# Interleaving gate scatter and row gathers, six row buffers, and one store of 384 columns a key

## The chip, the cores and the metric

The kernel runs on one core of one Trainium2 chip. The metric is the device time of one execution in microseconds (us). The engines are TensorE (PE, matmuls; PEld its weight loads), VectorE (DVE), ScalarE (ACT), GpSimd (POOL) and SyncE (SP, which here only issues DMAs). POOL issues the indirect DMAs, and those run on a queue of their own (q0); SP's DMAs are on q1.

## The reference, cut to what matters

Two transformer blocks follow each other, on 512 tokens of width 1024. The change lies in the second half of the first block, the retrieval over 128 x 128 single-neuron experts:

```
def peer(xn, wq, subkeys, u, v):
    ...
        e = i1 * N_KEYS + i2
        g = jax.nn.softmax(c_top, axis=-1)
        ue = jnp.take(u, e, axis=0)
        ve = jnp.take(v, e, axis=0)
        act = jax.nn.gelu(jnp.einsum('thkd,td->thk', ue, xb).astype(jnp.float32), approximate=False)
        return jnp.einsum('thk,thkd->td', (g * act).astype(xb.dtype), ve)
```

Each token picks 8 heads x 16 = 128 experts (slots). For each it needs the activation of that expert's row of u, the gate g, and the expert's row of v. The retention and attention before it and the whole second block after it are not touched.

## The kernel before, in words

The 512 tokens are four tiles of 128. The kernel treats them in different ways. For **tile 0** ("first") the activations of all experts are computed in a sweep over u and stored to `first_units_scratch`; then, per slot, one indirect DMA fetches the 128 tokens' activations (`fetch_unit`, L1476, 4 bytes a token) and one fetches their rows of v (`fetch_row`, L1482, 4 KB a token) into a row buffer, and DVE adds row times activation times gate to x (`add_row`, L1753). **Tile 1** ("second") is done in the same way, but later. **Tiles 2 and 3** are dense: their activations for all experts are multiplied by a gate matrix and by v in matmuls. The gate matrix of tile 2 ("added") is built by 128 indirect DMAs that add one gate a token into `gates_scratch` (`add_gates`, L1463); that of tile 3 ("built") is built by matmuls on one-hot tiles.

In order of time:

- **Sweep** (about 380 to 600 us): 32 steps of 4 keys, PE at L1637, ACT's Gelu at L1652, then a store. Beside it DVE chooses the experts of the tiles, one tile after the other (`choose_vector`), and ACT does one small Exp a tile for it (L1300). `pieces_in_sweep` spreads these pieces over the 32 steps.
- **Hidden** (about 600 to 1237 us): for j in 128 keys, SP loads 512 KB of u, ACT and DVE split it into a high and a low part (L1712, L1741), PE does 24 matmuls on the 384 tokens of tiles 1 to 3 (L1690), ACT applies Gelu (L1727), and SP stores the result: 256 columns (tiles 2 and 3) to `hidden_scratch`, 128 columns (tile 1) to `units_scratch`. DVE runs in order: in turn j it splits key j+2, does one piece of background work (the one-hot tiles, `make_hot`, and the sums of the built gates), and then the additions of tile 0's rows that are due: `first_rows_by(j)` of them, spread between turn `FIRST_ADD` and turn `LAST_ADD`.
- **Combine** (about 1237 to 1692 us): 64 steps of two keys, with the v rows loaded by SP (1 MB a step) and, every second step, the group of 4 keys of `gate_in`, `gate_built` and `hidden_in`; PE at L332 to L334. Beside it tile 1's rows go the way of tile 0's (L1846, L1853, L1973).
- **Second block** (to the end).

POOL runs in order too: `clear_gates`, `join_first`, `add_gates` (all 128 scatters, with a wait after every 16 for those before), `first_rows_pool` (8 units ahead, then a unit and a row in turn; a row waits until its buffer, one of `FIRST_ROWS` = 3, is free), `combine_pool`.

Of the kernel before, what the change touches and what calls it, by code (L numbers as in the profile page):

```python
# [5 lines left out]
F32 = mybir.dt.float32  # L6
# [4 lines left out]
ALU = mybir.AluOpType  # L11
# [3 lines left out]
P = 128  # L15
T = 512
D = 1024
# [10 lines left out]
PEER_HEADS, PEER_TOPK, N_KEYS = 8, 16, 128  # L28
# [990 lines left out]
TD = DENSE * P  # L1019
# [4 lines left out]
FIRST_ROWS = 3  # L1024
# [5 lines left out]
HOT = 16  # L1030
# [28 lines left out]
FIRST_ADD, LAST_ADD = 18, 118  # L1059
# [8 lines left out]
def pieces_in_sweep(q):  # L1068
    return CHOSEN_EARLY * (q + 1) // SWEEPS - CHOSEN_EARLY * q // SWEEPS
# [11 lines left out]
def stored(m, j):  # L1081

    return m.s.hidden_stored[j % OUTS], 32 * (j // OUTS + 1)
# [11 lines left out]
class Peer:  # L1095
    def __init__(self, m, keep):
# [45 lines left out]
        self.first_row = [region.tensor("first_row0", [P, D], F32)]  # L1142
        small_at = region.at
# [13 lines left out]
        self.first_row += [streaming.tensor(f"first_row{i}", [P, D], F32) for i in range(1, FIRST_ROWS)]  # L1157
# [236 lines left out]
def place(m, keep, p, t):  # L1394


    dve, s = m.dve, m.s
    v = dve.engine
    key1, key2, gate = (p.picked[:, i, :] for i in range(3))
    first, both = (tile[:, :] for tile in p.place_value)  # L1400
    dve.wait_ge(s.picked, t + 1)
    if t == ADDED:
        dve.step(v.tensor_tensor(p.place_square[:, :], keep.ident[:, :], keep.counting[:, :], ALU.mult))
        dve.settle()
        dve.step(v.tensor_reduce(p.token[:, 0:1], p.place_square[:, :], AX_X, ALU.add))
# [4 lines left out]
    of_key1, of_key2, of_token = {ADDED: (N_KEYS * P, P, 0), FIRST: (1, P, 1), SECOND: (P, P * P, 0)}[t]  # L1410
# [43 lines left out]
def add_gates(m, p):  # L1454
    pool, s = m.pool, m.s
    gates = m.dram["gates"].rearrange("a j t -> (a j t)").rearrange("(n a) -> n a", a=1)
    pool.wait_ge(s.gates_cleared, 16 * CLEARINGS)
    pool.wait_ge(s.gates_placed, 1)
    for head in range(PEER_HEADS):
        if head:  # L1460
            pool.wait_ge(s.gates_added, 16 * PEER_TOPK * head)
        for i in range(head * PEER_TOPK, (head + 1) * PEER_TOPK):
            pool.engine.indirect_dma_start(gates, bass.IndirectOffsetOnAxis(p.slot_place[ADDED][:, i:i + 1], 0), p.slot_gate[ADDED][:, i:i + 1], None,  # L1463
                                           compute_op=ALU.add).then_inc(s.gates_added, 16)


def first_rows_pool(m, p):
    pool, s = m.pool, m.s
    units = m.dram["first_units"].rearrange("t j a -> (t j a)").rearrange("(n a) -> n a", a=1)
    values = m.dram["peer_v"].rearrange("a b d -> (a b) d")  # L1470

# [12 lines left out]

    pool.wait_ge(s.gates_placed, 2)
# [5 lines left out]
    for i in range(HK):  # L1491
        if i + UNITS < HK:
            fetch_unit(i + UNITS)
        fetch_row(i)

# [132 lines left out]
def sweep_tensor(m, keep, p, background):  # L1628
    pe, s = m.pe, m.s
    pe.wait_ge(s.first_joined, 1)  # L1630
    for q in range(SWEEPS):
# [8 lines left out]
        for _ in range(BATCH * pieces_in_sweep(q)):  # L1640
            next(background, None)


def sweep_scalar(m, keep, p, background, hidden):
    act, s = m.act, m.s
    for q in range(SWEEPS):
# [7 lines left out]
        for _ in range(pieces_in_sweep(q)):  # L1654
            next(background, None)
# [11 lines left out]
def hidden_sync(m, keep, p, following):  # L1667
    sp, s = m.sp, m.s
    for j in range(N_KEYS):
# [3 lines left out]
        sp.engine.dma_start(m.dram["hidden"][:, j, :], p.hidden[j % OUTS][:, P:TU]).then_inc(s.hidden_stored[j % OUTS], 16)  # L1673
        sp.engine.dma_start(m.dram["units"][j], p.hidden[j % OUTS][:, 0:P]).then_inc(s.hidden_stored[j % OUTS], 16)
# [110 lines left out]
def combine_sync(m, keep, p):  # L1785
    sp, s = m.sp, m.s

    def load_gated(g):
# [8 lines left out]
        sp.engine.dma_start(p.hidden_in[at][:, :, :], m.dram["hidden"][:, keys, :]).then_inc(s.hidden_arrived[at], 16)  # L1797
# [38 lines left out]
def combine_pool(m, p):  # L1836

    pool, s = m.pool, m.s
    units = m.dram["units"].rearrange("j p t -> (j p t)").rearrange("(n a) -> n a", a=1)
# [18 lines left out]
    pool.wait_ge(s.gates_built, P // TWO)  # L1858
    for i in range(3):
        fetch_row(i)  # L1860
# [1244 lines left out]
def program(nc, dram):  # L3105
    dram["gates"] = nc.dram_tensor("gates_scratch", [P, N_KEYS, TA], F32).ap()
    dram["gates_built"] = nc.dram_tensor("built_scratch", [P, N_KEYS, P], F32).ap()
    dram["hidden"] = nc.dram_tensor("hidden_scratch", [P, N_KEYS, TD], F32).ap()
    dram["units"] = nc.dram_tensor("units_scratch", [N_KEYS, P, P], F32).ap()
# [14 lines left out]
    add_gates(m, p)  # L3124
    first_rows_pool(m, p)
# [55 lines left out]
```

## Time and profile before

| | us |
|---|---|
| runs shown | 2042.24, 2042.73, 2052.4 (median 2042.73) |
| the profiled execution, its own time | 2054.4 |
| its span, first to last instruction | 2053.1 |
| PE busy | 1884.6 (92%) |
| DVE busy | 1333.9 (65%) |
| POOL busy | 935.7 (46%) |
| ACT busy | 723.0 (35%) |

An engine's busy time counts its instructions, one after the other. Matmuls are pipelined, so PE's share says only that it seldom stands still. The profile names for every idle time what ended it, and an idle time matters only if what waits there is itself waited for.

### The profile page before, as it was taken

Reading aid. Unit: us, or ns where it says so; the run is one execution under the profiler, and the core shown is the slowest. Engines: PE = TensorE matmul, PEld = TensorE weight load, DVE = VectorE, ACT = ScalarE, POOL = GpSimd, SP = SyncE. Lnnn points to the kernel's source line nnn. Section 1 sums busy time; section 2 is a strip of 40 time slices with the busy share of each in tenths; the row PEclk is TensorE's granted clock in tenths of the full one; section 3 lists DMA queues with packets and bytes.
Section 4 is the critical chain, followed back from the end, with each engine's and each line's share of the span. In section 5 each row is a group of like instructions: output and inputs, shape, how many; then the busy total and the mean of one; then the engine's idle time right before and its main releaser. Section 6 shows DMA issues by size and latency. Waiting matters only on the chain.

```text
span 2053.1 us, 23883 instructions
## 1 busy us (share of the span) xinstructions
PE 1884.6 (92%) x8871; PEld 1527.0 (74%) x8871; DVE 1333.9 (65%) x2330; ACT 723.0 (35%) x1089; POOL 935.7 (46%) x708
## 2 busy tenths in 40 slices
PE   8999999999999329999999998888888889999999
PEld 6777888644469329999999996666667669787787
DVE  3454442777984028787766656888888895695344
ACT  4345432111123104444333343333333334635452
POOL 1000000037678777787666616777778720540000
PEclk9999999999999769999999999999999999999999
DMA  6521231799987439999999998999999962232122
GB/s 240 171 93 52 72 103 62 275 343 344 346 259 171 75 97 311 313 308 308 304 354 390 351 354 270 381 391 375 371 376 380 394 259 83 73 92 72 42 93 82
DMA packets 203427, 483.99 MB, mean 236 GB/s; under 512 B 46896, under 2 KB 82224, under 8 KB 193840
## 3 DMA queue, kind: packets, MB, share of 16 engines
q1 hardware_dynamic: 132304, 327.37, 45.7%
q0 software_dynamic: 65792, 142.84, 21.2%
q10 hardware_dynamic: 5216, 12.26, 1.6%
q8 instruction: 70, 1.15, 0.2%
q14 instruction: 45, 0.37, 0.0%
HBM read 429.89 MB, written 52.49 MB: 235 GB/s over the span
## 4 chain that ended last, share of the span: by engine, by line
PE 54%; DMA 12%; DVE 11%; POOL 11%; issue 8%; ACT 3%; SPq 0%; DVEq 0%; ACTq 0%; POOLq 0%
PE bank L1690 17%; POOL gates_scratch L1463 10%; PE bank L332 10%; PE bank L334 9%; PE bank L333 9%; DVE x L1973 5%; DMA hidden_in<-hidden_scratch 5%; DMA first_row<-in_peer_v,first_places 3%; PE bank L1637 2%; DMA gates_scratch<-slot_gate,slot_place 2%; DVE v_low L1962 2%; DMA v_raw<-in_peer_v 1%; DVE x L1753 1%; ACT w_high L1915 1%; PE bank L2388 1%
## 5 line engine op out<-in xcount | busy, mean ns | idle before, releaser
L1690 PE MATMUL bank<-xn_high,u_high 128*128 128x384 f32 x1024 | 348.0, 340 | 74.2 <-DVE u_low L1741 74.1
L1690 PE MATMUL bank<-xn_low,u_high 128*128 128x384 f32 x1024 | 358.1, 350 | 0.4 <-issue 0.4
L1690 PE MATMUL bank<-xn_high,u_low 128*128 128x384 f32 x1024 | 346.7, 339 | 0.3 <-issue 0.3
L1463 POOL DMA_INDIRECT gates_scratch<-slot_gate,slot_place x128 | 217.6, 1700 | 151.6 <-DVE slot_place L1416 76.0
L332 PE MATMUL bank<-v_high,w_high 128*128 128x512 f32 x512 | 214.8, 420 | 68.8 <-DVE v_low L1962 60.9
L325 DVE TENSOR_TENSOR weights_low<-weights_raw,weights_high 128x1024 fp32r<-128x1024 f32 (+1 forms) x105 | 127.7, 1217 | 228.6 <-ACT weights_high L314 228.5
L1690 PEld LDWEIGHTS bank<-xn_high,u_high 128*128 128x128 f32 x1024 | 193.5, 189 | 76.1 <-DVE u_low L1741 75.5
L1753 DVE SCALAR_TENSOR_TENSOR x<-first_row,first_unit,x 128x1024 f32<-128x1024 f32 x128 | 164.5, 1285 | 106.4 <-DMA first_row<-in_peer_v,first_places 87.0
L1637 PE MATMUL bank<-u_sweep,first_xn 128*128 128x512 f32 x512 | 220.1, 592 | 0.0
L1482 POOL DMA_INDIRECT first_row<-in_peer_v,first_places x128 | 167.7, 1310 | 92.8 <-DVE x L1753 62.1
L333 PE MATMUL bank<-v_low,w_high 128*128 128x512 f32 x512 | 210.0, 410 | 0.0
L334 PE MATMUL bank<-v_high,w_low 128*128 128x512 f32 x512 | 208.9, 408 | 0.0
L1846 POOL DMA_INDIRECT row<-in_peer_v,row_places x128 | 172.3, 1346 | 56.5 <-issue 35.5
L1690 PEld LDWEIGHTS bank<-xn_low,u_high 128*128 128x128 f32 x1024 | 195.6, 191 | 0.2 <-issue 0.2
L1741 DVE TENSOR_TENSOR u_low<-u_raw,u_high 128x1024 fp32r<-128x1024 f32 x128 | 156.1, 1220 | 60.7 <-ACT u_high L1712 36.3
L1853 POOL DMA_INDIRECT row_unit<-units_scratch,slot_place x128 | 156.9, 1226 | 83.3 <-DMA units_scratch<-hidden 44.5
L1690 PEld LDWEIGHTS bank<-xn_high,u_low 128*128 128x128 f32 x1024 | 193.4, 189 | 0.5 <-issue 0.5
L1637 PEld LDWEIGHTS bank<-u_sweep,first_xn 128*128 128x128 f32 x512 | 97.1, 190 | 121.5 <-issue 121.5
L332 PEld LDWEIGHTS bank<-v_high,w_high 128*128 128x128 f32 x512 | 102.4, 200 | 103.9 <-DVE v_low L1962 72.1
L1476 POOL DMA_INDIRECT first_unit<-first_units_scratch,slot_place x128 | 156.7, 1225 | 39.0 <-issue 39.0
L314 ACT ACTIVATE weights_high<-weights_raw 128x1024 fp32r<-128x1024 f32 (+1 forms) x105 | 109.3, 1042 | 183.3 <-PE bank L334 177.2
L1973 DVE SCALAR_TENSOR_TENSOR x<-row,row_unit,x 128x1024 f32<-128x1024 f32 x128 | 164.6, 1286 | 7.1
(354 smaller groups left out, 3550.0 us busy)
## 6 DMA issues: line engine op xcount, KB each, us to landing
u_sweep<-in_peer_u SPq DMA_DIRECT2D x128, 512.0 KB
u_raw<-in_peer_u SPq DMA_DIRECT2D x128, 512.0 KB
v_raw<-in_peer_v SPq DMA_DIRECT2D x64, 1024.0 KB
weights_raw<-in_w_in SPq DMA_DIRECT2D x62, 512.0 KB
hidden_scratch<-hidden SPq DMA_DIRECT2D x128, 128.0 KB
hidden_in<-hidden_scratch SPq DMA_DIRECT2D x32, 512.0 KB
gates_scratch<-nothing POOLq DMA_DIRECT2D x16, 512.0 KB, 2.9
weights_raw<-in_w_out SPq DMA_DIRECT2D x16, 512.0 KB
```

Of the source, the lines that this page charges most:

```text
L332: engine.matmul(out, lh, rh, start=first, stop=False)
L333: engine.matmul(out, lh, rl, start=False, stop=False)
L334: return engine.matmul(out, ll, rh, start=False, stop=last)
L1463: pool.engine.indirect_dma_start(gates, bass.IndirectOffsetOnAxis(p.slot_place[ADDED][:, i:i + 1], 0), p.slot_gate[ADDED][:, i:i + 1], Non ...
L1476: pool.engine.indirect_dma_start(p.first_unit[:, i:i + 1], None, units, bass.IndirectOffsetOnAxis(p.slot_place[FIRST][:, i:i + 1], 0)).the ...
L1482: pool.engine.indirect_dma_start(p.first_row[i % FIRST_ROWS][:, :], None, values, bass.IndirectOffsetOnAxis(p.first_places[:, i:i + 1], 0) ...
L1637: step = pe.engine.matmul(out, p.first_xn[:, k, :], p.sweep[at][:, :, k, :], start=k == 0, stop=k == KT - 1)
L1690: step = pe.engine.matmul(m.bank[b][:, 0:TU], left[:, k, :], right[:, k, P:T], start=(done == 0), stop=(done == 3 * KT - 1))
L1753: v.scalar_tensor_tensor(out=keep.x[:, 0, :], in0=p.first_row[i % FIRST_ROWS][:, :], scalar=p.first_unit[:, i:i + 1], in1=keep.x[:, 0, :], ...
L1846: pool.engine.indirect_dma_start(p.row[i % ROWS][:, :], None, values, bass.IndirectOffsetOnAxis(p.row_places[:, i:i + 1], 0)).then_inc(s.r ...
L1853: pool.engine.indirect_dma_start(p.unit[:, i:i + 1], None, units, bass.IndirectOffsetOnAxis(p.slot_place[SECOND][:, i:i + 1], 0)).then_inc ...
L1973: v.scalar_tensor_tensor(out=keep.x[:, 1, :], in0=p.row[i % ROWS][:, :], scalar=p.unit[:, i:i + 1], in1=keep.x[:, 1, :], op0=ALU.mult, op1 ...
```

## The change

It does six things.

1. POOL scatters the first five heads (80 of the 128 gates), then fetches 8 units, and from there on issues a unit, a row and one of the 48 remaining scatters in turn, until the scatters are used up.
2. Tile 0's row buffers go from 3 to 6. To make room the one-hot tiles are made for 8 tokens at a time, not 16 (`HOT`).
3. The rows are added between turns 5 and 114 of the hidden stage, not 18 and 118.
4. ACT's pieces for the choice of experts are issued two sweep steps earlier.
5. The 384 activations of a key leave in one store to one scratch, `hidden_scratch` of [128, 128 keys, 384]; `units_scratch` is gone. The group load of the dense tiles now reads 256 of each 384 columns, so its pieces are 1 KB and not 4 KB long, and tile 1's activations are gathered from the same scratch.
6. POOL waits for all of tile 0's additions before it fetches tile 1's first three rows.

```
-FIRST_ROWS = 3
+FIRST_ROWS = 6
-HOT = 16
+HOT = 8
-FIRST_ADD, LAST_ADD = 18, 118
+FIRST_ADD, LAST_ADD = 5, 114
+SCATTERED_FIRST = 5
-def pieces_in_sweep(q):
-    return CHOSEN_EARLY * (q + 1) // SWEEPS - CHOSEN_EARLY * q // SWEEPS
+def pieces_by(q, lead=0):
+    return CHOSEN_EARLY * min(max(q + 1 + lead, 0), SWEEPS) // SWEEPS if q >= 0 else 0
...
-def add_gates(m, p):
-def first_rows_pool(m, p):
+def gates_and_first_rows(m, p):
+    scattered = SCATTERED_FIRST * PEER_TOPK
+    for i in range(scattered):
+        add_gate(i)
     pool.wait_ge(s.gates_placed, 2)
     pool.wait_ge(s.sweep_summed, SWEEPS)
...
         if i + UNITS < HK:
             fetch_unit(i + UNITS)
         fetch_row(i)
+        if scattered < HK:
+            add_gate(scattered)
+            scattered += 1
...
 def sweep_scalar
-        for _ in range(pieces_in_sweep(q)):
+        for _ in range(pieces_by(q, 2) - pieces_by(q - 1, 2)):
...
 def hidden_sync
-        sp.engine.dma_start(m.dram["hidden"][:, j, :], p.hidden[j % OUTS][:, P:TU]).then_inc(s.hidden_stored[j % OUTS], 16)
-        sp.engine.dma_start(m.dram["units"][j], p.hidden[j % OUTS][:, 0:P]).then_inc(s.hidden_stored[j % OUTS], 16)
+        sp.engine.dma_start(m.dram["hidden"][:, j, :], p.hidden[j % OUTS][:, :]).then_inc(s.hidden_stored[j % OUTS], 16)
...
 def load_gated
-        sp.engine.dma_start(p.hidden_in[at][:, :, :], m.dram["hidden"][:, keys, :]).then_inc(s.hidden_arrived[at], 16)
+        sp.engine.dma_start(p.hidden_in[at][:, :, :], m.dram["hidden"][:, keys, P:TU]).then_inc(s.hidden_arrived[at], 16)
...
 def combine_pool
+    pool.wait_ge(s.rows_added, HK)
     for i in range(3):
         fetch_row(i)
```

Three places show how the instructions move. First POOL, around the start of tile 0's gathers, before (`slot_gate` and `slot_place` are the scatter's gates and places; a row "x15" stands for 15 alike):

```order
L1463 DMA gates_scratch<-slot_gate_99,slot_place_101 2097152x1 x15
L1463 DMA gates_scratch<-slot_gate_99,slot_place_101 2097152x1 [waits gates_added]
L1463 DMA gates_scratch<-slot_gate_99,slot_place_101 2097152x1 x15
L1476 DMA first_unit<-first_units_scratch,slot_place_102 128x1 [waits x_arrived3,ident_arrived,sweep_summed,gates_placed]
L1476 DMA first_unit<-first_units_scratch,slot_place_102 128x1 x8
L1482 DMA first_row_135<-in_peer_v,first_places 128x1024
L1476 DMA first_unit<-first_units_scratch,slot_place_102 128x1
L1482 DMA first_row_155<-in_peer_v,first_places 128x1024
```

and of the change, from the fifth head's scatters on:

```order
L1466 DMA gates_scratch<-slot_gate_99,slot_place_101 2097152x1 [waits gates_added]
L1466 DMA gates_scratch<-slot_gate_99,slot_place_101 2097152x1 x15
L1473 DMA first_unit<-first_units_scratch,slot_place_102 128x1 [waits x_arrived3,ident_arrived,sweep_summed,gates_placed]
L1473 DMA first_unit<-first_units_scratch,slot_place_102 128x1 x8
L1479 DMA first_row_135<-in_peer_v,first_places 128x1024
L1466 DMA gates_scratch<-slot_gate_99,slot_place_101 2097152x1 [waits gates_added]
L1473 DMA first_unit<-first_units_scratch,slot_place_102 128x1
L1479 DMA first_row_136<-in_peer_v,first_places 128x1024
L1466 DMA gates_scratch<-slot_gate_99,slot_place_101 2097152x1
L1473 DMA first_unit<-first_units_scratch,slot_place_102 128x1
```

The first unit stood behind 128 scatters and now stands behind 80; each of the first 48 rows is followed by a scatter.

Second DVE in turn 5 of the hidden stage, of the change (`slot_place`, `place_value`, `row_places` end the choice of the last tile; `u_low` is the split of the next keys):

```order
L1423 SCALAR_TENSOR_TENSOR place_value_179<-picked 128x128
L1429 CAST row_places<-place_value_179 128x128 [waits vector_step]
L1753 TENSOR_TENSOR first_unit<-first_unit,slot_gate_100 128x8 [waits units_arrived0,places_ready]
L1757 SCALAR_TENSOR_TENSOR x<-first_row_135,first_unit,x 128x1024 [waits rows_arrived2,row_weighed]
L1745 TENSOR_TENSOR u_low_154<-u_raw_145,u_high_151 128x1024 [waits u_high]
```

Before, the split of the next key followed the CAST at once, and the first `first_unit` stood 13 turns later. Third ACT in the sweep, before:

```order
L1652 ACTIVATE sweep_units_140<-bank 128x512 [waits x_arrived3,sweep_summed]
L1652 ACTIVATE sweep_units_141<-bank 128x512 [waits ident_arrived,sweep_summed]
L1652 ACTIVATE sweep_units_140<-bank 128x512 [waits x_arrived3,sweep_summed]
L1300 ACT_TABLE_LOAD
L1300 ACTIVATE picked<-picked 128x128 [waits gate_shifted]
```

and of the change:

```order
L1657 ACTIVATE sweep_units_143<-bank 128x512 [waits sweep_summed]
L1657 ACTIVATE sweep_units_144<-bank 128x512 [waits sweep_summed]
L1657 ACTIVATE sweep_units_143<-bank 128x512 [waits x_arrived3,sweep_summed]
L1657 ACTIVATE sweep_units_144<-bank 128x512 [waits ident_arrived,sweep_summed]
L1657 ACTIVATE sweep_units_143<-bank 128x512 [waits x_arrived3,sweep_summed]
L1303 ACT_TABLE_LOAD
L1303 ACTIVATE picked<-picked 128x128 [waits gate_shifted]
```

The first Exp stood behind seven Gelus of the sweep and now stands behind five.

## Rows read from the trace of the kernel before

**Rows 1.** The page: busy tenths in 40 slices of 51 us.

```profile
PE   8999999999999329999999998888888889999999
```

**Rows 2.** Waits of the whole run: engine, line, waited for: us, times, longest.

```profile
DVE x L1753 <- DMA first_row<-in_peer_v,first_places: 87.0, 45, 5.9
...
PE bank L1690 <- DVE u_low L1741: 74.1, 3, 68.6
...
DVE first_unit L1749 <- DMA first_unit<-first_units_scratch,slot_place: 71.3, 1, 71.3
...
DVE gate_total L1358 <- ACT picked L1300: 26.9, 3, 11.7
```

**Rows 3.** Timeline of POOL: start, duration, line, what, [idle before it].

```profile
443.46 1.68 POOL L1463 DMA_INDIRECT gates_scratch<-slot_gate,slot_place  x1 [76.03 <-DVE slot_place L1416]
...
519.59 1.55 POOL L1463 DMA_INDIRECT gates_scratch<-slot_gate,slot_place  x1 [6.00 <-DMA gates_scratch<-slot_gate,slot_place]
...
597.92 1.55 POOL L1463 DMA_INDIRECT gates_scratch<-slot_gate,slot_place  x1 [2.35 <-DMA gates_scratch<-slot_gate,slot_place]
...
634.61 2.18 POOL L1463 DMA_INDIRECT gates_scratch<-slot_gate,slot_place  x1 [1.86 <-DMA gates_scratch<-slot_gate,slot_place]
...
736.90 1.03 POOL L1476 DMA_INDIRECT first_unit<-first_units_scratch,slot_place  x1 [0.31 <-issue]
...
748.27 0.95 POOL L1482 DMA_INDIRECT first_row<-in_peer_v,first_places  x1 [0.30 <-issue]
```

**Rows 4.** Timelines of ACT and of DVE in the sweep.

```profile
420.52 0.60 ACT L1652 ACTIVATE sweep_units<-bank 128x512 f32<-128x512 f32 x1 [6.27 <-PE bank L1637]
...
429.64 0.29 DVE L1358 TENSOR_REDUCE gate_total<-picked 128x8 f32<-128x128 f32 x1 [11.71 <-ACT picked L1300]
```

**Rows 5.** Timeline of DVE in the hidden stage.

```profile
624.21 0.23 DVE L1426 CAST row_places<-place_value 128x128 uint32<-128x128 f32 x1
...
748.22 0.17 DVE L1749 TENSOR_TENSOR first_unit<-first_unit,slot_gate 128x8 f32<-128x8 f32 x1 [71.25 <-DMA first_unit<-first_units_scratch,slot_place]
752.86 1.28 DVE L1753 SCALAR_TENSOR_TENSOR x<-first_row,first_unit,x 128x1024 f32<-128x1024 f32 x1 [4.47 <-DMA first_row<-in_peer_v,first_places]
```

**Rows 6.** Stretches, L1476 alone: length, POOL busy (count), clock, DMA share, GB/s.

```profile
800.00:1000.00 200.00, 76.89 (x58) 1.00 0.93 310
1010.00:1200.00 190.00, 48.21 (x43) 0.98 0.98 357
```

**Rows 7.** The same stretches, L1482 alone.

```profile
800.00:1000.00 200.00, 76.83 (x57) 1.00 0.93 310
1010.00:1200.00 190.00, 65.48 (x52) 0.98 0.98 357
```

**Rows 8.** L1463 alone: one stretch, and min/median/max in ns.

```profile
600.00:680.00 80.00, 64.04 (x35) 1.00 0.72 174
...
L1463 POOL DMA_INDIRECT gates_scratch<-slot_gate,slot_place x128: 1546/1551/5567, 443.5 to 735.0; - x128
```

**Rows 9.** Stretches, all: PE, PEld, DVE, ACT, POOL busy (count), clock, DMA share, GB/s.

```profile
800.00:1000.00 200.00, 200.00 (x1156) 185.70 (x1155) 166.07 (x177) 81.87 (x133) 153.72 (x115) 1.00 0.93 310
1010.00:1200.00 190.00, 183.85 (x1036) 180.31 (x1036) 118.71 (x111) 65.11 (x94) 117.61 (x98) 0.98 0.98 357
1330.00:1500.00 170.00, 144.25 (x574) 114.39 (x573) 146.33 (x115) 56.95 (x35) 131.73 (x102) 0.93 0.99 382
```

**Rows 10.** Timeline of ACT: the Gelus of keys 48, 75 and 127.

```profile
883.32 0.49 ACT L1727 ACTIVATE hidden<-bank 128x384 f32<-128x384 f32 x1 [0.47 <-PE bank L1690]
...
1004.73 0.49 ACT L1727 ACTIVATE hidden<-bank 128x384 f32<-128x384 f32 x1 [2.80 <-PE bank L1690]
...
1236.08 0.49 ACT L1727 ACTIVATE hidden<-bank 128x384 f32<-128x384 f32 x1 [3.75 <-PE bank L1690]
```

**Rows 11.** L1741: min/median/max ns, first and last start.

```profile
L1741 DVE TENSOR_TENSOR u_low<-u_raw,u_high x128: 1207/1219/1228, 594.2 to 1227.2; 128x1024 fp32r<-128x1024 f32 x128
```

**Rows 12.** What ended the idle time ahead of L1951: us, times.

```profile
  DMA hidden_in<-hidden_scratch: 11.7, 9
```

More of the change, by code:

```diff
@@ L1081, in stored @@
 def stored(m, j):
-    return m.s.hidden_stored[j % OUTS], 32 * (j // OUTS + 1)
+    return m.s.hidden_stored[j % OUTS], 16 * (j // OUTS + 1)
 def first_rows_by(j):
@@ L1141, in __init__ @@
         hot_end = region.at
-        self.first_row = [region.tensor("first_row0", [P, D], F32)]
-        small_at = region.at
+        self.first_row = [region.tensor(f"first_row{i}", [P, D], F32) for i in range(FIRST_ROWS - 2)]
+        small_at = self.u_raw_at - 3136
+        assert region.at <= small_at
         self.first_xn = Region(nc, hot_end).tensor("first_xn", [P, KT, P], F32)
@@ L1156, in __init__ @@
         self.hidden = [streaming.tensor(f"hidden{i}", [P, TU], F32) for i in range(OUTS)]
-        self.first_row += [streaming.tensor(f"first_row{i}", [P, D], F32) for i in range(1, FIRST_ROWS)]
+        self.first_row += [streaming.tensor(f"first_row{i}", [P, D], F32) for i in range(FIRST_ROWS - 2, FIRST_ROWS)]
         assert streaming.at <= stream_end
@@ L1409, in place @@
     dve.settle()
-    of_key1, of_key2, of_token = {ADDED: (N_KEYS * P, P, 0), FIRST: (1, P, 1), SECOND: (P, P * P, 0)}[t]
+    of_key1, of_key2, of_token = {ADDED: (N_KEYS * P, P, 0), FIRST: (1, P, 1), SECOND: (N_KEYS * TU, TU, 0)}[t]
     dve.step(v.tensor_scalar(first, key1, float(of_key1), p.token[:, of_token:of_token + 1], ALU.mult, ALU.add))
@@ L1451, in join_first, with add_gate @@
     pool.engine.tensor_tensor(p.first_xn[:, :, :], high, low, ALU.add).then_inc(s.first_joined, 1)
-def add_gates(m, p):
+def gates_and_first_rows(m, p):
     pool, s = m.pool, m.s
     gates = m.dram["gates"].rearrange("a j t -> (a j t)").rearrange("(n a) -> n a", a=1)
[L1457 to L1464, printed above, removed]
-def first_rows_pool(m, p):
-    pool, s = m.pool, m.s
     units = m.dram["first_units"].rearrange("t j a -> (t j a)").rearrange("(n a) -> n a", a=1)
     values = m.dram["peer_v"].rearrange("a b d -> (a b) d")
+    def add_gate(i):
+        if i % PEER_TOPK == 0 and i:
+            pool.wait_ge(s.gates_added, 16 * i)
+        pool.engine.indirect_dma_start(gates, bass.IndirectOffsetOnAxis(p.slot_place[ADDED][:, i:i + 1], 0), p.slot_gate[ADDED][:, i:i + 1], None,
+                                       compute_op=ALU.add).then_inc(s.gates_added, 16)
     def fetch_unit(i):
@@ L1483, in fetch_row @@
                                        bass.IndirectOffsetOnAxis(p.first_places[:, i:i + 1], 0)).then_inc(s.rows_arrived[ROWS - FIRST_ROWS + i % FIRST_ROWS], 16)
+    pool.wait_ge(s.gates_cleared, 16 * CLEARINGS)
+    pool.wait_ge(s.gates_placed, 1)
+    scattered = SCATTERED_FIRST * PEER_TOPK
+    for i in range(scattered):
+        add_gate(i)
     pool.wait_ge(s.gates_placed, 2)
@@ L1639, in sweep_tensor @@
         m.bank_freed[b] = (s.sweep_out, q + 1)
-        for _ in range(BATCH * pieces_in_sweep(q)):
+        for _ in range(BATCH * (pieces_by(q) - pieces_by(q - 1))):
             next(background, None)
@@ L1838, in combine_pool @@
     pool, s = m.pool, m.s
-    units = m.dram["units"].rearrange("j p t -> (j p t)").rearrange("(n a) -> n a", a=1)
+    units = m.dram["hidden"].rearrange("a j t -> (a j t)").rearrange("(n a) -> n a", a=1)
     values = m.dram["peer_v"].rearrange("a b d -> (a b) d")
@@ L3107, in program @@
     dram["gates_built"] = nc.dram_tensor("built_scratch", [P, N_KEYS, P], F32).ap()
-    dram["hidden"] = nc.dram_tensor("hidden_scratch", [P, N_KEYS, TD], F32).ap()
-    dram["units"] = nc.dram_tensor("units_scratch", [N_KEYS, P, P], F32).ap()
+    dram["hidden"] = nc.dram_tensor("hidden_scratch", [P, N_KEYS, TU], F32).ap()
     dram["first_units"] = nc.dram_tensor("first_units_scratch", [P, N_KEYS, P], F32).ap()
@@ L3123, in program @@
     join_first(m, p)
-    add_gates(m, p)
-    first_rows_pool(m, p)
+    gates_and_first_rows(m, p)
     combine_pool(m, p)
```

## Prediction, on record before the change was run

> **What bounds the kernel now.** I read the slices first, then the waits, then the timelines of the engines that the waits name. The slices show PE at 8 or 9 tenths nearly everywhere, with one hole of two slices, at about 670 to 770 us [rows 1]. The waits say what it is: PE stood still for 68.6 us at once for DVE's `u_low`, and DVE for 71.3 us at once for the first `first_unit` [rows 2]. So the hole begins at POOL: it starts its scatters at 443.46, reaches the first unit at 736.90 and the first row at 748.27 [rows 3], while DVE had come to it at 677 (748.22 - 71.25 [rows 5]). DVE runs in order, so the splits that PE needs stand behind that wait. After the hole the hidden stage is bound by PE, with losses: from the Gelu of key 75 at 1004.73 to that of key 127 at 1236.08 are 52 keys in 231.4 us [rows 10]; at 1156 matmuls in 200 us [rows 9], 24 matmuls take 4.15 us, so 52 keys could take 216. These 15 us lie where the DMA engines are busy for 0.98 of the time [rows 9], and DVE waits there for rows, 87.0 us in 45 waits over the whole stage [rows 2]. The combine runs with the DMA engines at 0.99 and 382 GB/s [rows 9]; VectorE waits there for `hidden_in` only 11.7 us, in 9 of 32 groups [rows 12].
>
> **The change, part by part.** The hole looks like 69 us to be had. I count how much of it moves and how much goes.
>
> *POOL starts earlier.* DVE's choice for tile 2 waited 11.71 us for ACT's Exp [rows 4]. ACT reaches that Exp two sweep steps earlier, and a step is 6.27 + 0.60 = 6.87 us [rows 4], so 13.7 us: the wait goes. The scatters start at 443.46 - 11.7 = 431.8. The sweep itself is paced by PE (ACT waits 6.27 us a step for it), so it ends when it did.
>
> *80 scatters, not 128.* From 443.46 to 634.61, less the 1.86 us of the sixth head's wait, are 189.3 us [rows 3]. The fifth head's wait was 2.35 us, after the sweep; now it falls into it, where such a wait took 6.00 [rows 3]: 4 more. The 80 end at 625. The units ahead of the first row took 748.27 - 736.90 = 11.4 [rows 3], so row 0 is issued at 636.7, 111 us earlier than before. DVE wants it in turn 5, right after the CAST at 624.21 [rows 5], and has it 4.6 us after its issue (748.27 to 752.86 [rows 3, 5]): a wait of some 17 us, where 71 stood.
>
> *The new pace.* For the next 48 rows POOL issues a unit, a row and a scatter each. How long that takes decides this forecast, and the trace has no such stretch, so I bound it. From below: 1.55 for a scatter at its median [rows 8], about 0.95 and 1.0 for an undisturbed row and unit, and 0.30 ahead of each [rows 3]: 4.4 us. From above: beside a DVE that is busy for 166 of 200 us [rows 9] units took 1.33, rows 1.35 [rows 6, 7] and scatters in the hidden stage 1.83 [rows 8]: 5.4. POOL's instructions are longer where DVE works: the add at 634.61 took 2.18 [rows 3]. In the new stretch DVE waits for rows, and works about as densely as from 1010 to 1200 (118.7 of 190 us [rows 9]); there units took 1.12 and rows 1.26 [rows 6, 7]. With 1.7 for a scatter that is 5.0 us a row, which I take. Two waits between heads, 2 us each (nearest: the 1.86 and 2.35 of rows 3), come on top.
>
> DVE wants 128 rows in 109 turns, 1.17 a turn, and a key takes 4.5 us (27 keys from 883.32 to 1004.73 [rows 10]): a row every 3.8 us. POOL gives one every 5.0. So **the hole is not closed but spread**: until the scatters are used up, every key waits about a microsecond. The last of these rows, number 47, is issued at 636.7 + 47 x 5.0 + 4 = 875.7, arrives 4.6 later, and the addition (1.28 [rows 5]) and the next split (1.22 [rows 11]) end at 882.8. DVE wants this row in turn 45, and the split that follows it, in turn 46, is key 48's. With 4.5 us of matmuls its Gelu comes at 887.3. Before it came at 883.32 [rows 10]. **Term: +4 us** (bounds -24 at 4.4 and +23 at 5.4). Afterwards POOL needs about 3 us a row and is ahead.
>
> *After key 48.* Of the 15 us lost behind key 75, six buffers can cover DVE's waits, the store of a key is one DMA and not two, and the rows come at 1.17 a key instead of 1.28. Against it, bytes are the limit there, and buffers add none. I take 6 us back (bounds 0 and 15). **Term: -6.**
>
> *Combine.* `hidden_in` is now 512 pieces of 1 KB a group, not 128 of 4 KB. No row prices this. From below it costs nothing: the bytes are the same. For more, I compare the two stretches: 357 GB/s at 0.98 is 364 when busy, 382 at 0.99 is 386 [rows 9]. A key of the first moves some 1.39 MB (512 KB of u, 1.28 rows of 512 KB, 192 KB of activations): 3.82 us instead of 3.61. Laid on its 256 short store pieces, that is 0.21 x 16 / 256, so 13 ns a piece on one of 16 engines. 384 more pieces a group are then 0.3 us, 10 us over 32 groups, an estimate; since DVE has found its group there 23 times in 32 [rows 12], I take 6. **Term: +6** (0 to 37, the upper end below). The Trainium skill, DMA: Bandwidth & Descriptors, section Specifications, has pieces of 512 B and more at line rate; by it this term is 0 and the sum 6 us lower. No run here shows it yet.
>
> *At no cost:* POOL's wait for all of tile 0's additions before tile 1's first rows (the additions end in turn 113, and those rows are used only in the combine; without that cover it would be a row's 4.6 us); twice as many one-hot instructions of half the size on DVE (it waits for rows anyway while they last); one SP issue less a key.
>
> **Sum:** +4 - 6 + 6 = +4 us. The profiled execution took 2054.4 us for its span of 2053.1, so it would come to 2058; it lies 11.7 above the median of the runs, 2042.7. Carried over to that median: **2047 us**, no change that a measurement can tell (about 0.5%, 10 us).
>
> **The rivals.**
>
> *Faster: POOL undisturbed.* If the scatters between rows run at the lower bound, because DVE mostly waits in that stretch, the 47 rows take 28 us less and the time is 2047 - 28 = 2019; half of that gives 2033. For it: DVE does wait there by my own count. Against it: when a row comes, DVE does addition and split back to back, as POOL issues its next three.
>
> *Slower: `hidden_in` comes late.* Its pieces stand in SP's queue, the rows of v in POOL's. If a DMA engine takes them in turn, each of the (512 - 128) / 16 = 24 more pieces an engine lets one row piece of 4 KB go first: at 386 GB/s over 16 engines 0.17 us, so 4.1 us later a group. It decides where a group has less than that to spare, and while rows are under way; on the 9 groups that had none to spare [rows 12] that is 37 us: 2047 - 6 + 37 = 2078. For it: the DMA engines are full in that stage. Against it: what the rows gain early they don't take later, and rows are limited by DVE's additions. The Trainium skill, the same page, section Queues, rings and completion order, says that each engine goes round its queues packet by packet, and that a packet may hold several pieces; by the latter the price would be smaller. No row here shows the order.
>
> *Slower: POOL later or denser.* At 5.4 us a row the time is 2066; were ACT's Exp to come no earlier (its pieces stand elsewhere but do not move its wait), 12 us are added: 2059.
>
> **How the numbers follow.** The forecast, between 2033 and 2053, gets 0.45; the undisturbed POOL 0.25; late `hidden_in` 0.18; the later or denser POOL 0.12. So faster by over 0.5% has 0.25, within 0.5% has 0.45, slower has 0.30. The range goes from 2018, the end of the faster case, to 2072, most of the way into the slower ones; some 0.1 is left out on each side. The likeliest case's own range is its 20 us.
>
> **What would show it.** First scatter near 432; row 0 near 637; a wait of 15 to 20 us at the first `first_unit`, and then waits for rows spread over some 45 turns, with PE below full up to about 880 and no hole of two slices. Row 47 near 876, key 48's Gelu near 887, key 127's between 1225 and 1250; DVE's wait ahead of the gating of a group between 12 and 40 us in total. The forecast is wrong if the period of a row, while scatters last, is under 4.7 or over 5.3 us, if key 48 comes before 870, or if the combine grows by over 15 us.

## The result, and the profile after

The changed kernel takes 2071.26 us (median; 2068.33 to 2072.88), the one before 2047.57 in the same comparison: the ratio is 1.011, with an interval of 1.008 to 1.013. It is slower by 1%, inside the range given (1 us under its upper end of 2072), and 24 us above the time forecast.

The two profiled executions took 2071.98 and 2054.4 us, 17.6 apart. Two marks cut them into three stages: the Gelu of key 127, which ends the hidden stage, and VectorE's last `v_low`, which ends the combine. The timeline of ScalarE has the changed kernel's Gelus of keys 48, 75 and 127, to be held against [rows 10]. The two lines behind it are `v_low`'s, first of the kernel before, then of the changed one (min/median/max ns, first and last start).

```profile
893.85 0.49 ACT L1731 ACTIVATE hidden<-bank 128x384 f32<-128x384 f32 x1 [0.45 <-PE bank L1694]
...
1013.10 0.49 ACT L1731 ACTIVATE hidden<-bank 128x384 f32<-128x384 f32 x1 [2.72 <-PE bank L1694]
...
1236.29 0.49 ACT L1731 ACTIVATE hidden<-bank 128x384 f32<-128x384 f32 x1 [3.75 <-PE bank L1694]
```

```profile
L1962 DVE TENSOR_TENSOR v_low<-v_raw,v_high x64: 2283/2284/2293, 1213.0 to 1681.3; 128x2048 fp32r<-128x2048 f32 x64
```

```profile
L1967 DVE TENSOR_TENSOR v_low<-v_raw,v_high x64: 2283/2284/2294, 1213.2 to 1700.5; 128x2048 fp32r<-128x2048 f32 x64
```

| stage | before | after | difference |
|---|---|---|---|
| up to the Gelu of key 127 | 1236.1 | 1236.3 | +0.2 |
| from there to the last `v_low` | 445.2 | 464.2 | +19.0 |
| from there to the end of the span | 371.8 | 370.2 | -1.6 |

So the hidden stage ends when it did, and the loss is in the combine. The slices (PE, its granted clock) show the hole of [rows 1] gone, and a shallow trough of six slices in its place; the combine, from the 25th slice on, has 7s where [rows 1] has 8s:

```profile
PE   8999999999997878889999997878787789999999
...
PEclk9999999999999988999999999999999899999999
```

The waits of the whole run (engine, line, waited for: total, times, longest) answer to [rows 2, 12]. PE's one stand of 68.6 us has become 18 of 57.2 us together, VectorE's waits for rows have grown, and its wait for `hidden_in` went from 11.7 to 29.1 us:

```profile
DVE x L1757 <- DMA first_row<-in_peer_v,first_places: 110.6, 39, 5.2
PE bank L1694 <- DVE u_low L1745: 57.2, 18, 7.3
...
ACT v_high L1914 <- DMA v_raw<-in_peer_v: 52.4, 32, 4.6
DVE hidden_in L1956 <- DMA hidden_in<-hidden_scratch: 29.1, 12, 5.7
...
DVE first_unit L1753 <- DMA first_unit<-first_units_scratch,slot_place: 9.2, 1, 9.2
```

POOL's timeline (start, duration, line, what) has the first scatter, the fifth head's, row 0, row 47 and the last scatter, against [rows 3]:

```profile
431.64 1.69 POOL L1466 DMA_INDIRECT gates_scratch<-slot_gate,slot_place  x1 [64.23 <-DVE slot_place L1419]
...
587.95 1.55 POOL L1466 DMA_INDIRECT gates_scratch<-slot_gate,slot_place  x1 [6.24 <-DMA gates_scratch<-slot_gate,slot_place]
...
632.83 0.94 POOL L1479 DMA_INDIRECT first_row<-in_peer_v,first_places  x1 [0.30 <-issue]
...
878.72 0.94 POOL L1479 DMA_INDIRECT first_row<-in_peer_v,first_places  x1 [0.30 <-issue]
879.97 2.03 POOL L1466 DMA_INDIRECT gates_scratch<-slot_gate,slot_place  x1 [0.30 <-issue]
```

The start was as forecast (431.64; 632.83 for 636.7). A row takes (878.72 - 632.83) / 47 = 5.23 us. In the combine, the stretch of [rows 9] moves fewer bytes at nearly the same share of the DMA engines' time (0.98 for 0.99), 365 GB/s instead of 382:

```profile
1330.00:1500.00 170.00, 138.45 (x554) 110.35 (x553) 140.96 (x114) 55.72 (x35) 125.06 (x98) 0.91 0.98 365
```

**Theory:** in the hidden stage VectorE asks for rows faster than POOL gives them while scatters last, so the hole is spread over the keys; in the combine `hidden_in`, now in 512 pieces of 1 KB a group, lands late. **Rivals:** POOL's new wait (part 6) delays the combine; the bytes or the pitch, not the number of pieces, are the cause; POOL's sum of work fixes the end of the hidden stage.

### The profile page after: what moved, and what is told of

It reads as the page before. It is cut to its first block, busy times and chain, and to the rows that moved or that the text cites. A ratio compares the mean times of both kernels' runs of the same rounds, so it can differ in the third digit from the quotient of the medians.

```text
span 2070.7 us, 23802 instructions
## 1 busy us (share of the span) xinstructions
PE 1897.8 (92%) x8871; PEld 1533.4 (74%) x8871; DVE 1340.7 (65%) x2362; ACT 724.1 (35%) x1089; POOL 930.0 (45%) x708
## 4 chain that ended last, share of the span: by engine, by line
PE 48%; POOL 16%; DMA 12%; DVE 12%; issue 8%; ACT 3%; SPq 1%; DVEq 0%; ACTq 0%; POOLq 0%
PE bank L1694 14%; POOL gates_scratch L1466 10%; PE bank L332 9%; PE bank L334 9%; PE bank L333 9%; DMA hidden_in<-hidden_scratch 8%; DVE x L1978 4%; POOL first_row L1479 3%; POOL first_unit L1473 3%; DVE v_low L1967 2%; DMA gates_scratch<-slot_gate,slot_place 2%; DMA u_raw<-in_peer_u 2%; ACT w_high L1920 1%; PE bank L2393 1%; PE bank L1234 1%
## 5 line engine op out<-in xcount | busy, mean ns | idle before, releaser
L1694 PE MATMUL bank<-xn_high,u_high 128*128 128x384 f32 x1024 | 354.5, 346 | 57.3 <-DVE u_low L1745 57.2
L1466 POOL DMA_INDIRECT gates_scratch<-slot_gate,slot_place x128 | 229.8, 1795 | 131.2 <-DVE slot_place L1419 64.2
L1850 POOL DMA_INDIRECT row<-in_peer_v,row_places x128 | 180.3, 1408 | 91.5 <-DVE x L1978 41.1
L1479 POOL DMA_INDIRECT first_row<-in_peer_v,first_places x128 | 160.2, 1252 | 91.8 <-DVE x L1757 56.9
L1857 POOL DMA_INDIRECT row_unit<-hidden_scratch,slot_place x128 | 154.2, 1205 | 95.5 <-DMA hidden_scratch<-hidden 56.8
L1473 POOL DMA_INDIRECT first_unit<-first_units_scratch,slot_place x128 | 141.2, 1104 | 39.0 <-issue 39.0
```

Source lines behind the costliest of these rows:

```text
L1473: pool.engine.indirect_dma_start(p.first_unit[:, i:i + 1], None, units, bass.IndirectOffsetOnAxis(p.slot_place[FIRST][:, i:i + 1], 0)).the ...
L1479: pool.engine.indirect_dma_start(p.first_row[i % FIRST_ROWS][:, :], None, values, bass.IndirectOffsetOnAxis(p.first_places[:, i:i + 1], 0) ...
L1694: step = pe.engine.matmul(m.bank[b][:, 0:TU], left[:, k, :], right[:, k, P:T], start=(done == 0), stop=(done == 3 * KT - 1))
L1850: pool.engine.indirect_dma_start(p.row[i % ROWS][:, :], None, values, bass.IndirectOffsetOnAxis(p.row_places[:, i:i + 1], 0)).then_inc(s.r ...
```

## The experiments

Times are medians; ratios with intervals are to the kernel before on the same chip, whose medians were 2046.95 (first four runs), 2046.45 (second four), 2050.32 (next three) and 2047.05 (last). So kernels from different groups are compared across chips, on which the kernel before differed by up to 4 us. Stage times are of one profiled execution a kernel. Of each edit the lines that carry it are shown, the calls shortened.

### Part 5 undone

```diff
-dma_start(m.dram["hidden"][:, j, :], p.hidden[j % OUTS][:, :])
+dma_start(m.dram["hidden"][:, j, :], p.hidden[j % OUTS][:, P:TU])
+dma_start(m.dram["units"][j], p.hidden[j % OUTS][:, 0:P])
```

The group load takes its 256 columns in one piece again; parts 1 to 4 and 6 stay.

> The changed kernel with part 5 undone: two stores a key, two scratches, the group load in pieces of 4 KB again. Theory (the pieces of 1 KB make a group's activations land late): the combine goes back to its length before, some 17 us less, DVE's wait for hidden_in is near 12 us, and the time is 2047 to 2056, level with the kernel before. Rival (POOL's new wait for all of tile 0's additions costs the combine its start): the combine stays as long as in the changed kernel, DVE's wait for hidden_in stays near 29 us, and the time is near 2071.

2054.19 us, ratio 1.0032 (1.0018 to 1.0047). The combine, from 1241.3 to 1685.0, took 443.7, as before, and VectorE's wait for `hidden_in` was 9.9 us. The first two lines here are of this kernel, the third is its wait ahead of the gating:

```profile
L1732 ACT ACTIVATE hidden<-bank x128: 469/491/496, 603.9 to 1241.3; 128x384 f32<-128x384 f32 x128
...
L1968 DVE TENSOR_TENSOR v_low<-v_raw,v_high x64: 2281/2284/2294, 1218.2 to 1685.0; 128x2048 fp32r<-128x2048 f32 x64
...
DVE hidden_in L1957 <- DMA hidden_in<-hidden_scratch: 9.9, 8, 2.5
```

So part 5 is worth some 17 us of the loss (2071.26 - 2054.19, from two comparisons). POOL's new wait, still in this kernel, leaves the combine as long as before: that rival is out.

### Part 5 alone

The same lines the other way round, in the kernel before.

> The kernel before with part 5 alone: one store of 384 columns a key, one scratch, the group load in pieces of 1 KB. Theory (pieces of 1 KB): the hidden stage as before, the combine 15 to 20 us longer, time 2062 to 2070. Rival (POOL's new wait, or the six buffers and the new order): the combine as before, time 2043 to 2052.

2060.58 us, ratio 1.0063 (1.0039 to 1.0087), a little under what was expected; the combine, from 1228.1 to 1689.0, took 460.9, with 28.0 us of waiting for `hidden_in`. The layout harms without the rest of the change. The hidden stage ended 8 us earlier than before; that is not shown to be a gain from one store, since kernels with the same hidden stage also differ by so much (the changed one and those below: 1229.7 to 1239.5 with one store, 1229.8 and 1241.3 with two). The combine spreads less: over all kernels here with full rows and two buffers it took 443.7 to 445.4 us with long pieces (four kernels) and 458.6 to 464.2 with short ones (four).

### The same pitch, one long piece

```diff
-dma_start(p.hidden_in[at][:, :, :], m.dram["hidden"][:, keys, P:TU])
+dma_start(p.hidden_in[at][:, :, :], m.dram["hidden"][:, keys, :])
```

All 384 columns of the four keys are loaded, in 128 pieces of 6 KB: half as many bytes again, and as few pieces as before.

> The changed kernel, but the group load takes all 384 columns of its 4 keys, which lie in one run of 6 KB a partition, and the gating reads 256 of them: half as many bytes again, a quarter of the runs. Theory (it is the number of pieces): the combine shortens by 8 to 17 us against the changed kernel, time 2054 to 2063. Rival (it is the bytes that DMA moves in a full stage, or the scratch's pitch of 192 KB): 256 KB more a group are 0.7 us at 382 GB/s, 22 us over 32 groups, so the time rises to some 2085 to 2093.

2059.13 us, ratio 1.0055 (1.0036 to 1.0074); combine 452.4, wait 17.1 us. More bytes in fewer pieces cost less: of the 19 us, 12 come back. For these 12 bytes and pitch are out as the cause, and the number of pieces stays; whether the 7 that remain are the added bytes or the pitch this run doesn't tell.

### ScalarE's two steps alone

Only part 4, in the kernel before.

> The kernel before with part 4 alone: ACT's pieces two sweep steps earlier. Theory (the hole is POOL's chain of scatters, whose start waits for ACT's Exp): first scatter near 432, the hole of 68.6 us is 57, and the time is 11 to 12 us less, near 2036. Rival (what the hole gives up is lost again where the DMA engines are full, behind key 75): the hole shrinks but the time stays between 2043 and 2050.

2039.74 us, ratio 0.9966 (0.9949 to 0.9983); the hidden stage ends at 1219.4, the combine takes 444.6. PE's longest stand is 55.5 us instead of 68.6:

```profile
PE bank L1691 <- DVE u_low L1742: 59.9, 6, 55.5
```

So part 4 wins 7 us by itself, between the 11 to 12 of the theory and the next to nothing of the rival. Parts 1 to 3, which the kernel without part 5 has besides (part 6 costs nothing), then lose 2054.19 - 2039.74 = 14.5: spreading the hole was worse than shortening it. These steps (-7.2, +14.5, +17.1) lead from one kernel to the next, so their sum, +24.3, is the whole change whatever the parts do to each other; part 5 put into the kernel before cost 13.6 (2060.58 - 2046.95), not 17.1.

### A third `hidden_in` buffer

```diff
+        if g + 1 < GROUPS and g > 0:
+            load_hidden(g + 1)
...
+        sp.engine.dma_start(p.hidden_in[g % 3][:, :, :], m.dram["hidden"][:, keys, P:TU])
```

> The changed kernel with a third buffer for hidden_in, each group loaded one group (4 keys) earlier; its 512 pieces of 1 KB stay. Theory (the pieces arrive late, turn by turn with the row pieces, and the lateness is all the harm): a group has 14 us more to arrive, VectorE's wait ahead of the gating falls from 29 us to under 6, the combine, from the last Gelu of the hidden stage to the last v_low, falls from 464 to 445 to 450, and the time to about 2053 (2048 to 2059). Rival (the pieces cost the DMA engines time that v's rows then lack, however early they are asked for): the wait ahead of the gating goes, but waits for v's rows grow in its place, the combine stays at 455 or more, and the time at 2062 or more. The hidden stage ends within 5 us of 1236 by both.

2057.78 us, ratio 1.0048 (1.0033 to 1.0064); combine 1676.1 - 1229.7 = 446.4. The wait for `hidden_in` is gone, though it takes as long to land; waits for `v_raw` grew from 52.4 to 80.9 us, without much harm:

```profile
ACT v_high L1924 <- DMA v_raw<-in_peer_v: 80.9, 34, 4.9
```

So in this kernel the harm is lateness, hardly DMA time as such. The profiled execution was the fastest of six, 8.6 us below their median; by the medians the third buffer gives back 13.5 us (2071.26 - 2057.78). The hidden stage ended 6.6 us earlier than after, just outside what both theories said.

### Three buffers and one store in the kernel before

Parts 4 and 5 and the third buffer, in the kernel before.

> The kernel before with three things alone: ACT's pieces two sweep steps earlier (measured alone: 7 to 17 us), one store of 384 columns a key (measured with the short pieces: 8 us less in the hidden stage, 16 more in the combine), and a third hidden_in buffer with each group loaded one group earlier. If the short pieces' harm is lateness alone, the combine is 445 to 450, the hidden stage ends near 1211, and the time is 2025 to 2036, below both kernels. If their harm is DMA time, the combine stays at 455 or more and the time is 2038 to 2050.

2042.83 us, ratio 0.998 (0.996 to 0.9999). No wait for `hidden_in` is listed, but waits for `v_raw` are 101.7 us, and the combine takes 1674.1 - 1219.4 = 454.7:

```profile
ACT v_high L1919 <- DMA v_raw<-in_peer_v: 101.7, 39, 5.3
```

Here only part of the harm went, and the rival came closer (455 or more, 2038 to 2050). Why a third buffer gives back nearly all in one kernel and less than half in the other stays open. Two things bear on it: the profiled execution lay 8.6 us below its median there and 4.4 above it here, and the short pieces take 8 us more of the DMA engines' time (worked out below), near the 10.1 by which this combine is longer than with part 4 alone (444.6). The 8 us looked for from one store did not come.

### Additions from turn 18

```diff
-FIRST_ADD, LAST_ADD = 5, 114
+FIRST_ADD, LAST_ADD = 18, 114
```

> The changed kernel with tile 0's rows added between turns 18 and 114, not 5 and 114. Theory (from turn 5 on VectorE wants a row every 3.9 us and POOL gives one every 5.2, so the keys wait for rows that could have been added later): POOL fills six buffers while VectorE does nothing but splits, PE's waits for u_low fall from 57 us to under 40, key 48's Gelu comes before 890, the hidden stage ends 5 to 20 us before 1236, and the time is 2050 to 2066. Rival (POOL's sum of work, its 128 rows and units and 48 scatters, fixes the end wherever the additions begin): the same end of the hidden stage, 1233 to 1240, and 2068 to 2073. A second rival (the additions are denser, 128 in 96 turns, and VectorE and the DMA engines lose as much later as is won early): key 48 earlier, but the end within 3 us of 1236.

2052.81 us, ratio 1.0032 (1.0019 to 1.0045). The hidden stage ends 18 us earlier, at 1217.9, and PE's waits for `u_low` are 43.9 us (not under 40, as I had expected):

```profile
PE bank L1694 <- DVE u_low L1745: 43.9, 13, 5.4
```

Asking later, with the same work on POOL, helps: POOL's sum of work is not the bound. Key 48's Gelu came at 850.16, 44 us earlier than in the changed kernel, and 25 of them were lost again behind it, so the second rival holds in part.

### All scatters first

```diff
-SCATTERED_FIRST = 5
+SCATTERED_FIRST = 8
```

> The changed kernel with all eight heads scattered ahead of the first unit, so without the turns of unit, row and scatter; additions still from turn 5. Theory (128 scatters at 2.4 us end near 720): first unit near 718, first row near 730, VectorE waits about 100 us at its first first_unit (633.6 less 9 to 728), a hole of some 80 to 100 us comes back; then a row every 2.3 to 3.5 us. The hidden stage ends 20 to 40 us after 1236 and the time is 2090 to 2110. Rival (the turns of three give back in pace what they win in start: period 5.2 against 3): the hidden stage ends within 10 us of 1236 and the time stays between 2062 and 2081.

2099.43 us in its one execution. The first row is issued at 732.27, the hole is back, and the hidden stage ends at 1265.2, 29 us later than after:

```profile
DVE first_unit L1753 <- DMA first_unit<-first_units_scratch,slot_place: 107.9, 1, 107.9
```

So the interleaving does give a head start; the change spends it at once by asking from turn 5.

### Rows asked for at POOL's pace

The kernel with part 5 undone, and in `first_rows_by`:

```diff
-    return min(HK, max(0, (j + 1 - FIRST_ADD) * HK // (LAST_ADD - FIRST_ADD)))
+    if j < 67:
+        return min(48, max(0, (j - 9) * 5 // 6))
+    return min(HK, 48 + (j - 67) * 80 // 54)
```

> The changed kernel with the two stores and long pieces of before, and tile 0's rows demanded at POOL's own pace: 48 rows from turn 11 to 67 (a row every 1.2 turns, 5.4 us), the other 80 from there to turn 121 (1.48 a turn). Theory (the spread waits for u_low, 53 to 55 us from 600 to 900, come only from asking for rows faster than POOL gives them while scatters last): these waits fall under 20 us, key 48's Gelu comes before 865, the hidden stage ends 1190 to 1205, the combine keeps its 444, and the time is 2005 to 2022, below both kernels. Rival (the dense second half then lacks DMA time or POOL's pace of about 3 us a row): u_low's waits after 900 grow to 15 us and more, the stage ends 1210 to 1225, and the time is 2025 to 2040.

**1982.22 us, ratio 0.968 (0.965 to 0.972): below both kernels**, and 72 us below the same kernel with the change's own demand. Its slices have no trough in the hidden stage, key 48's Gelu comes at 810.99, and PE's waits for `u_low` are 8.3 us:

```profile
PE   7999999999999999999999997889797889999999
...
PEclk9999999999999999999999999999999999999999
```

```profile
PE bank L1697 <- DVE u_low L1748: 8.3, 8, 2.1
```

```profile
810.99 0.49 ACT L1734 ACTIVATE hidden<-bank 128x384 f32<-128x384 f32 x1 [0.34 <-PE bank L1697]
```

```profile
L1734 ACT ACTIVATE hidden<-bank x128: 471/491/496, 604.3 to 1161.8; 128x384 f32<-128x384 f32 x128
```

With part 5 undone and the change's own demand key 48 came at 894.15:

```profile
894.15 0.49 ACT L1732 ACTIVATE hidden<-bank 128x384 f32<-128x384 f32 x1 [0.48 <-PE bank L1695]
```

So the whole gain, 83 us, lies ahead of key 48, while unit, row and scatter take turns; from there to key 127 the paced kernel took 350.8 us instead of 347.1. So the later end of its additions (turn 121 and not 114) is not what wins.

POOL went no faster: its row 0 was issued at 636.78 and row 47 at 884.13, so 5.26 us a row. These two lines are POOL's:

```profile
636.78 0.95 POOL L1481 DMA_INDIRECT first_row<-in_peer_v,first_places  x1 [0.30 <-issue]
```

```profile
884.13 1.20 POOL L1481 DMA_INDIRECT first_row<-in_peer_v,first_places  x1 [0.31 <-issue]
```

The stage ended 28 us before the earliest that I expected, and the time was 23 us under the range. The stretch from 640 to 880 us shows why (PE, PEld, DVE, ACT, POOL busy with counts, clock, DMA share, GB/s; first the changed kernel, then the one with part 5 undone, then the paced one):

```profile
640.00:880.00 240.00, 193.73 (x1011) 178.28 (x1012) 129.00 (x145) 66.53 (x104) 197.68 (x139) 0.91 0.77 219
```

```profile
640.00:880.00 240.00, 195.78 (x1012) 179.89 (x1012) 131.46 (x147) 66.59 (x105) 197.63 (x140) 0.90 0.77 221
```

```profile
640.00:880.00 240.00, 240.00 (x1407) 226.20 (x1406) 168.05 (x194) 99.25 (x153) 198.40 (x137) 1.00 0.89 267
```

I had counted PE's idle time alone, 44 us in this stretch with part 5 undone. But the 1012 matmuls there took 0.193 us each, against 0.171 in the paced kernel: 23 us more, at a granted clock of 0.90, between short stands, instead of 1.00. As the rows set the pace of the keys, I take it that the slower matmuls fill time in which a key would have waited anyway: a part of the same loss, which the waits don't show. That is argued, not shown by a run.

### Rows of 64 columns in the combine, with short and with long pieces

```diff
+    pieces = m.dram["peer_v"].rearrange("a b (c d) -> (a b c) d", d=64)
...
-        pool.engine.indirect_dma_start(p.row[i % ROWS][:, :], None, values,
+        full = i < ROWS
+        pool.engine.indirect_dma_start(p.row[i % ROWS][:, 0:D if full else 64], None, values if full else pieces,
```

> The changed kernel; tile 1's rows after the first few are fetched 64 columns wide instead of 1024 (256 B a token and not 4 KB, from other places of v), so the computation of tile 1's rows is left out in part; the same number of instructions, waits and additions. hidden_in keeps its 512 pieces of 1 KB. Theory (a group's pieces are taken in turn with the row pieces of the other queue, and wait for those): hidden_in lands in about the time that it takes with long pieces in the companion kernel, within 0.4 us (it is 12.0 against 10.9 us with full rows), VectorE's wait for it falls from 29 us to under 6, and the combine is within 4 us of the companion's. Rival (1 KB pieces cost time by themselves): the 1.1 us between the two layouts stay, and with them 4 us or more of the combine.

> The companion: the changed kernel with two stores and hidden_in in 128 pieces of 4 KB, and tile 1's rows after the first few 64 columns wide, so that computation is left out in part in the same way. By both theories VectorE's wait for hidden_in is under 5 us; what tells them apart is the difference to the kernel with short pieces.

Both leave out most of each of tile 1's rows after the first few. 2040.54 and 2037.32 us, an execution each. The combine took 1667.5 - 1232.9 = 434.6 with short pieces and 1664.3 - 1229.8 = 434.5 with long ones; neither waits for `hidden_in`. It lands in 6.7 and 6.5 us (first line: short pieces), against 12.0 and 10.9 with full rows (the last two lines: the changed kernel and the one with part 5 undone):

```profile
DMA to landing us min/median/max: 6.0/6.7/11.2
```

```profile
DMA to landing us min/median/max: 5.8/6.5/8.4
```

```profile
DMA to landing us min/median/max: 6.2/12.0/17.5
```

```profile
DMA to landing us min/median/max: 5.5/10.9/14.2
```

So 1 KB pieces cost the stage nothing by themselves: they cost it only beside 4 KB row pieces on the other queue, with the DMA engines full (their share is 0.69 here and 0.98 there). Whether the turns between the queues or the full engines matter more, these runs can't tell, since shorter rows take away both. The trace also times every piece. From 1330 to 1500 us a 1 KB piece of `hidden_in` took 49 ns on its engine and a 4 KB piece 166 with short rows, and 50 and 169 with full ones (the changed kernel and the one with part 5 undone): in both cases four short pieces take some 30 ns more than a long one, but with short rows the engines have that time to spare. The Trainium skill, DMA: Bandwidth & Descriptors, section Specifications, has pieces of 512 B and more at line rate: by the stage's time the pair with short rows agrees (434.6 against 434.5 us), the pair with full rows doesn't (464.2 against 443.7), and by the time of a piece neither does.

One pair can mislead on how late a load lands. Over the kernels with full rows and two buffers the medians overlap, 11.4 to 12.0 us with short pieces and 10.9 to 11.7 with long ones (four kernels and three). The slowest loads don't: 17.0 to 18.4 us against 14.1 to 14.9. Here are the lines of part 5 alone and of the paced kernel:

```profile
DMA to landing us min/median/max: 6.2/12.0/17.0
```

```profile
DMA to landing us min/median/max: 6.0/11.4/14.9
```

### Both repairs with the one store

The changed kernel with the paced demand and the third buffer.

> The changed kernel, its one store of 384 columns kept, with tile 0's rows demanded at POOL's pace (measured with two stores: 1982 us, hidden stage ends 1162) and a third hidden_in buffer loaded one group earlier (measured with the change's own pace: the combine 446 us instead of 464). Theory: both repairs add up: the hidden stage ends 1152 to 1164 (one store in place of two was worth 0 to 8 us there), the combine is 446 to 455, and the time is 1972 to 1990. Rival (in the combine the short pieces then take their DMA time from v's rows, as in the kernel before with three buffers, 454.7 us): combine 455 or more and the time 1990 to 2000.

1985.32 us, ratio 0.971 (0.969 to 0.973); hidden stage to 1160.8, combine 1606.7 - 1160.8 = 445.9. Both repairs add up: neither stage is longer than with its own repair alone. The time is not told apart from the paced kernel with two stores, so one store for two wins nothing that these runs can see.

## Why the prediction was right on the hidden stage and 24 us short

The likeliest case, no change that a measurement can tell, did not come. The time lies in the range only because the slower rivals had drawn its end to 2072, and by one of the signs that the prediction names (the combine grows by over 15 us) the forecast was wrong there.

**The start: right.** The first scatter (431.64 for 431.8) and row 0 (632.83 for 636.7) came as worked out. The wait before the first addition was shorter, 13 us for 17, from the CAST, at 624.21 here too, to the addition at 637.40: 9.2 at the first `first_unit`, where 15 to 20 had been named, and the rest behind it.

**The new pace: right, a little small.** 5.23 us a row for 5.0, inside the bounds. Key 48 came at 893.85 for 887.3, so this term was +10.5 and not +4. Its reading, that the hole is not closed but spread because VectorE asks for 1.17 rows a turn, is what the paced kernel confirms: with the same 5.26 us a row, asked for no faster, the stage ends 79 us (1241.3 - 1161.8) earlier than with part 5 undone. The rival of an undisturbed POOL is out: the period was not shorter where VectorE waited (5.23) than where it didn't (5.26).

**After key 48: right, a little small.** From key 48 to key 127 the changed kernel took 342.4 us instead of 352.8: -10.3 for -6, inside the bounds. Of it 8.2 lie behind key 75, where the term was worked out (223.2 instead of 231.4 [rows 10]). The whole stage came out at +0.2 for -2; that it is so close is luck in part, since the two terms were off by +6.5 and -4.3.

**The combine: the step that failed first.** "I take 6", between 0 and 37, was +19 by the profile and +17 by the times. What came is the lateness of the rival "`hidden_in` comes late", at half of its price: 17.4 us more waiting (29.1 - 11.7) where I had worked out 37. The price of a piece was not what failed. I had 13 ns for each added piece; by the trace's times it is 11 (four of 50 against one of 169, three of them added), so 8 us over 32 groups where I had 10. What failed is the wait: I took less than the pieces' own time, because most groups had been found there, and in the sum I put the turns with the other queue at nothing. But the slowest loads came 3 us later. The rival's 4.1 us a group, a row piece let first by each added piece, is too much. The trace doesn't name a piece's engine, but for nine in ten pieces another starts 3 to 4 ns before their end, far above chance. Matched so, a row piece came next behind 15 to 22 of 100 short pieces and behind 35 to 40 of 100 long ones (four kernels each). That is 30 to 70 more row pieces a group, or 0.3 to 0.7 us later at 0.17 us a row piece, shared by 16 engines: an estimate, but far from 4.1.

**The carry-over: the step that failed next.** The sum made the profiled execution 2058; it was 2071.98, 14 us more, and the combine is 13 of them. The other 11 are in the subtraction of 11.7 us that the profiled execution of before lay above its median: the changed kernel's lay 0.7 above its own. Of the 11.7, 4.8 came from a median of only three runs: with a fourth, of 2053.69, it rose from 2042.73 to 2047.57. Where that execution of before lost the rest isn't settled; hidden stages of the same code ended up to 12 us apart.

**At no cost: right.** POOL's new wait and the halved one-hot tiles: the combine with both takes 443.7, and the paced kernel, with both, has PE busy for all of the 240 us from 640 to 880.

## What to carry to other kernels

When a producer starts earlier but at a slower pace, set the consumer's demand to that pace: an engine that works in order turns every early request into a wait for whatever stands behind it, and a hole spread over many short waits cost as much here as the hole had (1236.3 against 1236.1). Price the pieces of a transfer in the stage where they move, beside the other queue's pieces there, and ask what its slowest load will do, not its median; where a load can't be had in long pieces, ask for it a group earlier (that gave back 18 us of the combine in one kernel and 6 in another). Don't carry a profiled execution's distance from its median over to another kernel.

## What the runs showed of the hardware

- POOL issues a unit, a row and a scatter in 5.2 us whether VectorE is busy for 129 of the 240 us from 640 to 880 (the changed kernel) or for 168 (the paced one): 5.23 and 5.26.
- TensorE's granted clock was 0.90 from 640 to 880 us with 44 us of idle time in short stands, and 0.86 in the kernel before with 69 us of it, nearly all in one stand, so part of those stretches ran at the lower of its two levels (1.2 and 2.4 GHz); with no idle time it was 1.00.
- With the DMA engines full, 512 pieces of 1 KB landed in 12.0 us, the slowest in 17.5 (the changed kernel), 128 of 4 KB in 10.9 and 14.2 (part 5 undone), 128 of 6 KB, with half as many bytes again, in 12.5 and 14.5; VectorE waited 29.1, 9.9 and 17.1 us for them. A piece of 1 KB took an engine 50 ns, one of 4 KB 169.
